# Sample output product in four column strips with a selection matrix, six buffers for cached values, history turned in two halves

## The diff under test

The output product is given another order and place: the contraction's eight tiles of 128 are dealt to four groups of two, and group `g` writes 8 rows at PSUM partition `32 * g` instead of all eight accumulating in one place. The first half of the output columns is finished before the second, and each half is copied out on its own signal, now in 128 partitions. The turn back becomes a product with `sel4` (128 x 8, one where the partition is the column's number modulo 32), which turns and adds the four strips at once. Values get a list of buffers of their own: the two new ones (4 and 5) hold values 0 and 1 and later 6 and 7, the old four hold values 2 to 5. The history rows are turned in two parts, the second behind the sample sums. VectorE makes `sel4` with one more instruction.

```diff
--- before.py
+++ after.py
@@ -1724,7 +1724,8 @@
         x_re = [reg(f"x_re{i}", [P, D], o) for i, o in enumerate((8320, 9344, 10368, 24928))]
         xs_re = reg("xs_re", [B, D], 32624)
         hs8 = reg("hs8", [P, KT, T], 0)
-        ckv = [reg(f"ckv{i}", [P, 2, D], o) for i, o in enumerate((20704, 22752, 24800, 32576))]
+        ckv = [reg(f"ckv{i}", [P, 2, D], o) for i, o in enumerate((20704, 22752, 24800, 32576, 27888, 18656))]
+        V_BUF = (4, 5, 0, 1, 2, 3, 4, 5)
         qb = reg("qb", [P, 2, D], 16576)
         qs_tok = reg("qs_tok", [B, SEQ], 15600)
         qs_rows = reg("qs_rows", [32 + B, D], 26848, F32R)
@@ -1739,7 +1740,8 @@
         xp = reg("xp", [HB, NMEM], 10880)
         o_half = reg("o_half", [P, 2 * P], 11136)
         xO = reg("xO", [P, SEQ], 8832)
-        co_row = reg("co_row", [B, D], 9856)
+        co_row = reg("co_row", [P, D], 9856)
+        sel4 = reg("sel4", [P, B], 9680)
         wS = [reg(f"wS{i}", [P, 2, D], o) for i, o in enumerate((0, 2048, 4160, 6208))]
         mkT = reg("mkT", [P, KT, NMEM], 27888)
         hs2 = reg("hs2", [P, 2, T], 29936)
@@ -1772,7 +1774,7 @@
              "c_made prod_ready hi_made gs_lo kq_ready "
              "xa_scored xa_t xa_rec ta_full ta_read co_half ws_full so_pe so_act so_dve").split())
         co_free = [sem("co_free0"), sem("co_free1")]
-        ckv_full = [sem(f"ckv_full{i}") for i in range(4)]
+        ckv_full = [sem(f"ckv_full{i}") for i in range(6)]
 
 
         def sp_stream(sp, stage, start=0):
@@ -1976,7 +1978,7 @@
         TA_MID = {9: [(1, 0)], 10: [(1, 1)], 11: [(4, 0)], 12: [(5, 1)], 13: [(6, 1)], 14: [(7, 1)]}
         TA_FIRST = {8: [(0, 0)], 9: [(2, 0)], 10: [(3, 0)], 11: [(4, 1)]}
         TA_LAST = {6: ["q0"], 7: ["q1"], 8: [(0, 1)], 9: [(2, 1)], 10: [(3, 1)], 11: [(5, 0)], 12: [(6, 0)], 13: [(7, 0)]}
-        SO_TURNED, SO_CO, SO_BACK, SO_SUMS = range(1, 5)
+        SO_TURNED, SO_CO, _, SO_BACK, SO_SUMS = range(1, 6)
         SO_EXP, SO_VALUES, SO_ROWS, SO_RSTD, SO_HI, SO_GELU = range(1, 7)
         SO_MAX, SO_P, SO_MASKED, SO_OUT, SO_ADDED, SO_SCALED, SO_LO, SO_HIST, SO_CONV = range(1, 10)
         SO_Y = SO_CONV + 2
@@ -2161,8 +2163,9 @@
                 pe_sample_v(pe, b)
             pe_sample_out(pe)
             pe_sample_co(pe)
-            pe_hist(pe)
+            pe_hist(pe, 0)
             pe_sample_norm(pe)
+            pe_hist(pe, 1)
             pe.wait_ge(nlo_ready, 3 * KT)
             pe.wait_ge(so_dve, SO_LO)
 
@@ -2401,8 +2404,8 @@
         def load_cache(eng, n):
 
             name = "cache_mem_k" if n < B else "cache_mem_v"
-            eng.dma_start(ckv[n % 4][:], A[name][0, n % B].rearrange("(t p) h d -> p t (h d)", p=P)).then_inc(
-                ckv_full[n % 4], 16)
+            i = n % 4 if n < B else V_BUF[n - B]
+            eng.dma_start(ckv[i][:], A[name][0, n % B].rearrange("(t p) h d -> p t (h d)", p=P)).then_inc(ckv_full[i], 16)
 
         def act_cache(act):
             act.wait_ge(mk_ready, 1)
@@ -2425,8 +2428,20 @@
                              ).then_inc(raw_full[s], 16)
 
             def cache(n):
-                sp.wait_ge(*((xs_scored, n - 3) if n - 4 < B else (xs_used, n - 4 - B + 1)))
+                sp.wait_ge(xs_scored, n - 3)
                 load_cache(sp, n)
+
+            def value(b):
+                if b == 0:
+                    sp.wait_ge(xa_scored, N_ATT // 2)
+                elif b == 1:
+                    sp.wait_ge(xa_done, H)
+                    sp.wait_ge(mem_stored, 32)
+                elif b < 6:
+                    sp.wait_ge(xs_scored, b + 3)
+                else:
+                    sp.wait_ge(xs_used, b - 5)
+                load_cache(sp, B + b)
 
             def rows(i):
                 sp.dma_start(wS[i][:], w[2 * P * i:2 * P * (i + 1)].rearrange("(t p) c -> p t c", p=P)).then_inc(ws_full, 16)
@@ -2448,17 +2463,19 @@
             rows(0)
             rows(1)
             cache(7)
-            cache(8)
+            value(0)
+            value(2)
             weights(7)
+            value(1)
             sp.wait_ge(y_lo, Y_PARTS + KT)
             rows(2)
             rows(3)
-            cache(9)
+            value(3)
             up(0)
-            cache(10)
+            value(4)
             up(1)
-            for n in range(11, 2 * B):
-                cache(n)
+            for b in range(5, B):
+                value(b)
             sp.wait_ge(xs_used, B)
             sp.wait_ge(mem_stored, 32)
             sp.dma_start(hist_rows[:], A["state_conv"][0].rearrange("b j c -> (b j) c")).then_inc(hist_in, 16)
@@ -2518,6 +2535,7 @@
                 V(v.tensor_copy(xSm[:, b].rearrange("p t (h b) -> p t h b", h=H)[:, :, :, b], w[:, :, :, b]))
             dve.sem_inc(ta_read, 1)
             dve.sem_inc(so_dve, 1)
+            V(v.tensor_reduce(sel4[:], ident[:].rearrange("p (g r) -> p r g", g=4)[:, 0:B], AX, ALU.add))
 
         def act_sample_soft(act):
             act.wait_ge(so_dve, SO_MAX)
@@ -2529,11 +2547,11 @@
             if b == 0:
                 pe.wait_ge(so_dve, SO_MASKED)
                 pe.wait_ge(rq_ready, H)
-            pe.wait_ge(ckv_full[b % 4], 16 * (B // 4 + b // 4 + 1))
+            pe.wait_ge(ckv_full[V_BUF[b]], 16 * (B // 4 + 1 if V_BUF[b] < 4 else b // 6 + 1))
             for half in range(2):
                 for t in range(2):
                     r = HB * (2 * half + t)
-                    m = nc.tensor.matmul(TB[r:r + HB, :], xSm[:, b, t, :], ckv[b % 4][:, t, half * SEQ:(half + 1) * SEQ],
+                    m = nc.tensor.matmul(TB[r:r + HB, :], xSm[:, b, t, :], ckv[V_BUF[b]][:, t, half * SEQ:(half + 1) * SEQ],
                                          start=(b == 0), stop=(b == B - 1))
             m.then_inc(xs_used, 1)
 
@@ -2566,26 +2584,27 @@
             pe.wait_ge(so_dve, SO_OUT)
             pe.wait_ge(ws_full, 16 * 4)
             pe.wait_ge(ta_read, len(TA_USES))
-            for k in range(KT):
-                for half, bank in enumerate((TA, TB)):
-                    m = nc.tensor.matmul(bank[0:B, :], oS[:, k, :], wS[k // 2][:, k % 2, half * SEQ:(half + 1) * SEQ],
-                                         start=(k == 0), stop=(k == KT - 1))
-            m.then_inc(so_pe, 1)
+            for half, bank in enumerate((TA, TB)):
+                for t in range(2):
+                    for g in range(4):
+                        m = nc.tensor.matmul(bank[32 * g:32 * g + B, :], oS[:, 2 * g + t, :],
+                                             wS[g][:, t, half * SEQ:(half + 1) * SEQ], start=(t == 0), stop=(t == 1))
+                m.then_inc(so_pe, 1)
 
         def pe_sample_norm(pe):
 
             pe.wait_ge(so_act, SO_ROWS)
             for k in range(KT):
-                m = nc.tensor.transpose(TA[:, k * B:(k + 1) * B], co_row[:, k * P:(k + 1) * P], ident[0:B, 0:B])
+                m = nc.tensor.matmul(TA[:, k * B:(k + 1) * B], co_row[:, k * P:(k + 1) * P], sel4[:], start=True, stop=True)
             m.then_inc(so_pe, 1)
             pe.wait_ge(so_dve, SO_ADDED)
             nc.tensor.matmul(TB[:, 0:B], ones[:], sqT[:], start=True, stop=True).then_inc(so_pe, 1)
 
         def act_sample_co(act):
             a = nc.scalar
-            act.wait_ge(so_pe, SO_CO)
             for half, bank in enumerate((TA, TB)):
-                S(a.copy(co_row[:, half * SEQ:(half + 1) * SEQ], bank[0:B, :]))
+                act.wait_ge(so_pe, SO_CO + half)
+                S(a.copy(co_row[:, half * SEQ:(half + 1) * SEQ], bank))
             act.sem_inc(so_act, 1)
             act.wait_ge(so_pe, SO_SUMS)
             S(a.activation(rstdS[:], TB[:, 0:B], ACT.Ln, bias=epsc[:], scale=1.0 / D))
@@ -2608,16 +2627,15 @@
             v.tensor_tensor(alo[:, :, SEQ:T], hS[:], ahi[:, :, SEQ:T].bitcast(F32), ALU.subtract).then_inc(so_dve, 1)
 
 
-        def pe_hist(pe):
+        def pe_hist(pe, i):
 
             pe.wait_ge(hist_in, 16)
             pe.wait_ge(rstd_ready, 3)
-            for i in range(2):
-                bank = pe_bank(pe, 2 + i)
-                for f in range(NFT):
-                    m = nc.tensor.transpose(bank[:, f * 2 * B:(f + 1) * 2 * B],
-                                            hist_rows[:, (i * NFT + f) * P:(i * NFT + f + 1) * P], ident[0:2 * B, 0:2 * B])
-                m.then_inc(bank_full[2 + i], 1)
+            bank = pe_bank(pe, 2 + i)
+            for f in range(NFT):
+                m = nc.tensor.transpose(bank[:, f * 2 * B:(f + 1) * 2 * B],
+                                        hist_rows[:, (i * NFT + f) * P:(i * NFT + f + 1) * P], ident[0:2 * B, 0:2 * B])
+            m.then_inc(bank_full[2 + i], 1)
 
         def taps(j):
```

## What the kernel has to compute

```python
D_MODEL = 1024; H_C = 4; DH_C = 256; N_MEM = 256; DEC_BATCH = 8; D_FF = 2816

def finish_layer(x, y_m, y_a, mem_k, mem_v, conv_hist, lp):
    B, T, _ = x.shape
    x = x + jnp.concatenate([y_m, y_a.astype(y_m.dtype)], axis=-1) @ lp['w_out']
    h = rms_norm(x, lp['norm_cross'])
    q = rms_norm((h @ lp['w_cq']).reshape(B, T, H_C, DH_C), lp['cq_norm'])
    s = jnp.einsum('bthd,bmhd->bhtm', q, mem_k.astype(q.dtype)).astype(jnp.float32) * (DH_C ** -0.5)
    p = jax.nn.softmax(s, axis=-1).astype(x.dtype)
    o = jnp.einsum('bhtm,bmhd->bthd', p, mem_v.astype(x.dtype)).reshape(B, T, D_MODEL)
    x = x + o @ lp['w_co']
    h = rms_norm(x, lp['norm_ffn'])
    u = h @ lp['w_up']
    u_ext = jnp.concatenate([conv_hist.astype(u.dtype), u], axis=1)
...
```

## Where the time went without the edit

| | |
|---|---|
| three runs, median | 1170.56 us |
| the profiled execution: its time, its span | 1174.57 us, 1172.8 us |
| busy PE, DVE, ACT, POOL | 1053.1 us (90%), 582.4 us (50%), 490.0 us (42%), 403.6 us (34%) |
| mean DMA rate | 104 GB/s |
| value loads (`ckv<-in_cache_mem_v`) | 8 of 1024 KB |
| load of the history rows | 352 KB, issued at 741.42, 5.2 us to landing |

### Its profile

The page is one execution under the profiler, slowest core; times in us unless marked ns, Lnnn a source line. Parts: engine busy times, 40 slices in busy tenths (PEclk is TensorE's granted clock), DMA queues, the critical chain, the costliest instruction groups (busy, mean ns, idle before and its releaser), DMA issues.

```text
span 1172.8 us, 19742 instructions
## 1 busy us (share of the span) xinstructions
PE 1053.1 (90%) x7760; PEld 934.4 (80%) x7760; DVE 582.4 (50%) x1056; ACT 490.0 (42%) x964; POOL 403.6 (34%) x201
## 2 busy tenths in 40 slices
PE   3998988999799787897899998899999999999997
PEld 3977877899544676796898774189999999998996
DVE  3389999995867776433214546123333344310000
ACT  5343566543555334223344433035555555523212
POOL 3322322222312367232221554024444444443441
PEclk9998999998777889899999998789999999999999
DMA  5323322322322467354111294413333333322322
GB/s 146 91 64 85 100 64 63 101 55 73 108 58 58 162 188 226 93 179 163 52 57 37 88 358 160 131 36 90 89 90 90 92 94 95 91 84 74 98 83 89
DMA packets 165330, 121.80 MB, mean 104 GB/s; under 512 B 7383, under 2 KB 154421, under 8 KB 164974
## 3 DMA queue, kind: packets, MB, share of 16 engines
q1 hardware_dynamic: 149536, 96.35, 27.3%
q10 hardware_dynamic: 12848, 14.08, 3.6%
q0 software_dynamic: 2880, 10.49, 3.1%
HBM read 111.81 MB, written 9.27 MB: 103 GB/s over the span
## 4 chain that ended last, share of the span: by engine, by line
PE 61%; DVE 18%; issue 10%; ACT 5%; DMA 3%; POOL 2%; ACTq 1%; DVEq 0%; POOLq 0%
PE PS L247 43%; PE PS L2096 3%; DVE tk L681 3%; DVE tiny L680 2%; PE PS L2571 1%; PE PS L2042 1%; POOL wlo L1802 1%; PE PS L1034 1%; PE PS L2025 1%; DMA raw<-in_w_cv 1%; PE PS L1365 1%; DMA ckv<-in_cache_mem_v 1%; PE PS L2536 1%; PE PS L1355 1%; PE PS L1367 1%
## 5 line engine op out<-in xcount | busy, mean ns | idle before, releaser
L1802 POOL TENSOR_TENSOR wlo<-raw,whi 128x1024 fp32r<-128x1024 f32 x84 | 200.9, 2393 | 393.3 <-ACT whi L953 393.3
L247 PE MATMUL PS<-ahi,whi 128*128 128x260 f32 (+1 forms) x1408 | 298.1, 293 | 5.6 <-POOL wlo L1802 3.6
L247 PE MATMUL PS<-ahi,wlo 128*128 128x260 f32 (+1 forms) x1408 | 286.5, 285 | 0.0
L247 PE MATMUL PS<-alo,whi 128*128 128x260 f32 (+1 forms) x1408 | 285.9, 285 | 0.0
L953 ACT CAST whi<-raw 128x1024 fp32r<-128x1024 f32 x108 | 113.1, 1048 | 304.1 <-PE PS L247 256.0
L247 PEld LDWEIGHTS PS<-ahi,whi 128*128 128x128 f32 (+1 forms) x1408 | 221.3, 191 | 13.3 <-issue 11.1
L247 PEld LDWEIGHTS PS<-alo,whi 128*128 128x128 f32 (+1 forms) x1408 | 219.7, 191 | 0.0
L247 PEld LDWEIGHTS PS<-ahi,wlo 128*128 128x128 f32 (+1 forms) x1408 | 219.5, 190 | 0.0
L2950 POOL TENSOR_TENSOR wlo<-raw,whi 128x1024 fp32r<-128x1024 f32 (+1 forms) x31 | 74.9, 2416 | 206.4 <-ACT whi L2988 206.4
L2696 DVE SCALAR_TENSOR_TENSOR PS<-ub,cw,PS 128x512 f32<-128x512 f32 x44 | 33.2, 755 | 157.3 <-ACT PS L2674 157.3
L247 PE MATMUL PS<-gHi,whi 128*128 128x260 f32 x352 | 71.1, 283 | 0.0
(11 more groups left out here) (536 smaller groups left out, 1786.8 us busy)
## 6 DMA issues: line engine op xcount, KB each, us to landing
raw<-in_w_up SPq DMA_DIRECT2D x44, 512.0 KB, 3.8
raw<-in_w_in SPq DMA_DIRECT2D x30, 512.0 KB, 3.8
ckv<-in_cache_mem_v SPq DMA_DIRECT2D x8, 1024.0 KB, 5.5
raw<-in_w_down SPq DMA_DIRECT2D x16, 448.0 KB, 3.6
raw<-in_w_ck SPq DMA_DIRECT2D x8, 512.0 KB, 4.3
raw<-in_w_cv SPq DMA_DIRECT2D x8, 512.0 KB, 4.3
raw<-in_w_out SPq DMA_DIRECT2D x8, 512.0 KB, 4.2
ckv<-in_cache_mem_k ACTq DMA_DIRECT2D x4, 1024.0 KB, 8.3
```

The costliest lines, as they stand in the source:

```text
L247: ins = nc.tensor.matmul(out[0:m, half, 0:HALF], w[:, s, k, 0:m], x[:, k0 + k, half * HALF:(half + 1) * HALF], start=(first and k == 0 and ...
L1802: nc.gpsimd.tensor_tensor(wlo[:, s], raw[:, s], whi[:, s].bitcast(F32), ALU.subtract).then_inc(split_full[s], 1)
```

## Expected

The eight sample rows' serial chain before the up-projection was taken as the bound. Values minus 5.9, product minus 11.7, history minus 1.4 and turn back plus 2.1 sum to minus 16.9: 1153.6, said as 1154 us, range 1149 to 1161.

## Measured

The kernel now needs 1.6% less time.

The changed kernel takes 1152.19 us (median of 4 runs, 1151.63 to 1155.6) against 1171.24 us for the kernel before (median of 4 runs, 1167.3 to 1174.74). The ratio is 0.9842, with a 95% interval of 0.9816 to 0.9868: faster by 1.6%, 19.05 us by the medians. The profiled execution took 1151.91 us, with a span of 1150.2 us.

The account below looks back on a forecast made before the run.

Parts of the forecast that it names:

- this stretch is a serial chain: Before the up-projection: the eight sample rows must finish cross-attention and output product first, TensorE otherwise idle; minus 16.9 us summed.
- The product: Output product on four strips, four records abreast: 5 us taken (6.5 low clock, 3.4 full) instead of 16.75, minus 11.7.
- The values: Value loads before the output product: two late loads instead of four, stage ending near 735.5 instead of 741.4, minus 5.9 us.
- The limit that was named behind the loads: After the value loads: VectorE's prompt norm ends near 736.0, so more than the predicted saving would not help.
- The history: After the output product: one half leaves the path, fitting under small VectorE and ScalarE steps behind the sums, minus 1.4 us.
- The turn back: After the product: eight transposes become selection products of 16 records, 1.5 to 4.5 us, 3 taken, instead of 0.86; plus 2.1.
- The full-height copies: Copies of the output product become full height, but one runs beside the second half's product: no cost.
- The slower way out: Output product: strips not side by side, half clock, plus 7.9; turn plus 3.6, no value gain; about 1180 us, slower 0.02.

## Afterwards

### Why the prediction was right, and which terms were off

The prediction was 1154 us, in a range of 1149 to 1161; measured were 1152.19. The main cause of the gain is the output product of the eight sample rows: put on four strips of PSUM partitions it takes 5.82 us of the serial chain instead of 16.75. With all parts back in one strip and everything else of the change kept, the product took 16.08 us and the kernel 1166.33 us, 14 us more than the changed kernel and only 0.4% faster than the one before. In the traces the stretch from the first value matmul to the up-projection is 17.6 us shorter: 10.9 by the product, 6.1 by the values, 1.4 by the history and 0.2 behind the turn back, less the 1.0 that the turn back costs.

- That this stretch is a serial chain, so that what is saved in it comes off the end: right. That stretch took 43.98 us before and 26.36 after; 16.9 us less were predicted, 17.6 traced and 19.05 timed. Of the remaining 1.4 us, 0.8 is the part behind the stretch in the two traces (404.2 and 403.4 us), and the rest is less than the runs of either kernel spread.
- The product, said to be 5 us, between 3.4 and 6.5 by the clock: 5.82, with a granted clock of 0.50 in its first 3.49 us. Its bounds were nearly right: with both halves of the history put ahead of the turn back it took 3.62 us at full clock, with the values in four buffers 6.54 us at 0.50 and then 0.60. Strips of eight columns do run four abreast: 32 records at full clock took 3.62 us, and one strip takes 0.43 us a record, 13.8 us for 32. That is 3.8 times. The page "TensorE: Matmul & The Clock Gate" of the Trainium skill (Part 3: Packing small matmuls) states 2.38 times for three column tiles. The traces agree in kind and, with 3.8 for four strips, lie nearer to the number of strips.
- The values, said to end 5.9 us sooner with two late loads instead of four: the part up to the product is 6.14 us shorter. With four buffers put back alone it took 19.69 us instead of 13.88 and the kernel 1159.9 us. The limit that was named behind the loads is real as well: the copy of the values' result now waits for the last cast of the prompt's norm, which stands ahead of it on ScalarE and ends at 731.27, while the last value matmul ends at 730.62. More buffers would give nothing here. The one instruction added to VectorE, which makes the selection matrix, was not in the sum; it takes 0.2 us (from 720.46) at the head of that norm, and so stands in the chain.
- The history, said to give 1.4 us: 1.39. With both halves ahead of the turn back again, it cost 1.37 us there. The second half lies beside the small steps of VectorE and ScalarE; it ends 0.2 us after the last of them, within the 0.45 us by which the first matmul follows that step.
- The turn back, said to cost 2.1 us more: the step that missed in size. It costs 1.04 us (1.90 instead of 0.86). The price of 3 us was taken from the two records of the product with the ones matrix, 0.61 us at half clock. The clock is only part of the miss: at full clock the same two records took 0.39 us, and 16 at that price would be 3.1 us. Sixteen in a row took 0.12 us each at full clock, so a pair that stands alone is dearer than two records of a run. In the kernel with four value buffers the 16 took 2.28 us, at a granted clock of 0.79.
- The full-height copies, said to cost nothing: right. The second copy of 0.59 us ends at 740.85, under the history rows, which end at 741.59.
- The slower way out, about 1180 us if the strips don't run side by side and the clock stays at half, did not come: they ran side by side, and even in one strip the clock rose within the product. Its price of 0.77 us a record was too low (seven records were counted where the last had only begun): at half clock the records of one strip start 0.85 us apart, which makes 27.3 us for 32 and not 24.6. By its own terms (7.9 and 3.6 us more than 1170.56) it comes to 1182.

### What to carry to other kernels

A product with few stationary columns that stands alone on the serial path leaves room beside it: here four records ran in the 0.43 us that one took. Deal its contraction to four strips of PSUM partitions and let the next step, here the turn back, add them by a selection matrix. That cost 1.0 us and saved 10.9. Tiles that are only waiting for a buffer belong in any memory whose last reader is done before the chain begins, and independent small work goes behind the first short step of another engine, not ahead of it; read each of these from the chain, since afterwards the values and the prompt's norm end within 0.7 us of each other, and the clock moves the product by more than that.

### What the runs showed of the hardware that was not expected

The same 32 records took 3.62 us with both halves of the history ahead of the turn back, 5.34 with the strips issued one after the other, 5.82 in the changed kernel and 6.54 with the values in four buffers, by the granted clock (1.00; 0.59 then 0.77; 0.50 then 0.79; 0.50 then 0.60): the lengths of the stretches times their clocks add up to 3.58 to 3.63 us in all four. In the kernel with the history ahead, the clock was 1.00 from the last value batches through a stretch of 2.73 us with four records and on through the product:

```profile
731.60:733.67 2.07, 1.10 (x12) 0.16 (x8) 2.03 (x4) 1.18 (x2) 0.00 (x0) 1.00 0.04 16
733.67:736.40 2.73, 0.66 (x4) 0.42 (x4) 1.79 (x6) 0.59 (x2) 0.00 (x0) 1.00 0.79 132
736.40:740.02 3.62, 3.62 (x33) 0.84 (x34) 0.00 (x0) 0.59 (x1) 0.00 (x0) 1.00 0.99 219
```

In the changed kernel it was 0.62 in a like pause of 3.13 us with four records, although the code of the two is the same up to the product. The value matmuls before the pause were not alike: their weight loads came 0.43 us apart, as at full clock, at first and again from 725.15 on in the changed kernel, but 0.86 apart in the other until 728.01 and 0.43 only from 728.47 on. Which difference kept the clock up is not shown. What is shown is that a short stage can move by 2.2 us between executions whose instructions, up to its end, are the same, and that single executions can't rank variants closer than that.

Matmuls of different strips ran side by side even when each strip's two matmuls were issued in a row: the product took 5.34 us, where starts in the order of issue would need 25 record times, 10.7 us at full clock. The same page of the Trainium skill (Part 3, What overlaps and what doesn't) has matmuls start and end in strict order. This run does not agree with that for column strips. How far ahead the engine looks was not tried.

Weight loads of the next round were all done while the strips before them were at work. In the kernel with the history ahead, eight fell within the first 0.12 us of the product and then four in each round:

```profile
736.40 0.12 PEld L2590 LDWEIGHTS PS<-wS,oS 128*8 128x8 f32 x8 [1.63 <-DVEq L2580]
736.84 0.11 PEld L2590 LDWEIGHTS PS<-wS,oS 128*8 128x8 f32 x4 [0.32 <-issue]
737.27 0.11 PEld L2590 LDWEIGHTS PS<-wS,oS 128*8 128x8 f32 x4 [0.32 <-issue]
```
